# Four RMS norms streamed beside the products that feed them, half of the tokens at a time

**Trace summary.** The page is one execution under the profiler, slowest core; times in us unless marked ns, Lnnn a source line. Parts: engine busy times, 40 slices in busy tenths (PEclk is TensorE's granted clock), DMA queues, the critical chain, the costliest instruction groups (busy, mean ns, idle before and its releaser), DMA issues. The chain is left out here.

```text
span 5163.6 us, 46563 instructions
## 1 busy us (share of the span) xinstructions
PE 4767.3 (92%) x19101; PEld 2426.8 (47%) x19101; DVE 1380.7 (27%) x2610; ACT 1003.7 (19%) x1773; POOL 516.4 (10%) x525
## 2 busy tenths in 40 slices
PE   7999999899999999989999998789989986899997
PEld 3444444344444444434444444344578842344443
DVE  2000000244444444323212100343056724100001
ACT  1000000144444444110000000322222213000001
POOL 0000000032222222200000000100033300000000
PEclk9999999999999999999999999999989988999998
DMA  2111111111111110112222111022111102888886
GB/s 83 37 37 41 41 41 40 38 44 36 36 39 38 35 38 15 37 47 84 74 65 90 53 39 35 18 61 60 33 67 51 60 25 95 317 301 303 307 305 207
DMA packets 334626, 435.39 MB, mean 84 GB/s; under 512 B 61536, under 2 KB 262990, under 8 KB 334416
## 3 DMA queue, kind: packets, MB, share of 16 engines
q1 hardware_dynamic: 328352, 410.40, 24.0%
q0 software_dynamic: 4752, 17.30, 1.4%
q10 hardware_dynamic: 1312, 4.72, 0.2%
HBM read 394.62 MB, written 33.57 MB: 83 GB/s over the span
## 5 line engine op out<-in xcount | busy, mean ns | idle before, releaser
L730 PE MATMUL bank<-hT,ring 128*128 128x512 f32 x1536 | 688.7, 603 | 26.0 <-ACT mix_r L813 14.2
L325 PE MATMUL bank<-hT,ring 128*128 128x512 f32 x1408 | 612.5, 596 | 19.5 <-DVE hT L272 19.5
L349 PE MATMUL bank<-ffn_hidden,ring 128*128 128x512 f32 x1408 | 608.1, 595 | 12.9 <-DMA ring<-in_w_ffn_down 12.0
L334 PE MATMUL bank<-hT,ring 128*128 128x512 f32 x1408 | 607.9, 592 | 0.0
L730 PEld LDWEIGHTS bank<-hT,ring 128*128 128x128 f32 x1536 | 290.8, 193 | 386.8 <-issue 341.7
L325 PEld LDWEIGHTS bank<-hT,ring 128*128 128x128 f32 x1408 | 268.1, 191 | 354.9 <-issue 333.8
L349 PEld LDWEIGHTS bank<-ffn_hidden,ring 128*128 128x128 f32 x1408 | 268.3, 191 | 350.5 <-issue 336.5
L334 PEld LDWEIGHTS bank<-hT,ring 128*128 128x128 f32 x1408 | 267.5, 190 | 336.7 <-issue 336.7
L377 DVE TENSOR_TENSOR ffn_hidden<-bank,temp 128x512 f32<-128x512 f32 x88 | 60.9, 692 | 1067.8 <-PE bank L334 1067.8
L368 ACT ACTIVATE temp<-bank 128x512 f32<-128x512 f32 x88 | 52.5, 597 | 1162.7 <-DVE ffn_hidden L377 594.7
L2376 PE MATMUL bank<-more,hidT 128*128 128x512 f32 x512 | 224.0, 595 | 12.7 <-ACT hidT L2406 12.7
(11 more groups left out here) (387 smaller groups left out, 5192.3 us busy)
## 6 DMA issues: line engine op xcount, KB each, us to landing
ring<-in_w_gate SPq DMA_DIRECT2D x64, 1024.0 KB, 7.1
more<-in_w_up SPq DMA_DIRECT2D x64, 1024.0 KB, 5.4
more<-in_w_down SPq DMA_DIRECT2D x64, 1024.0 KB, 4.9
ring<-in_w_ffn_gu SPq DMA_DIRECT2D x44, 1024.0 KB, 5.1
ring<-in_w_in SPq DMA_DIRECT2D x76, 512.0 KB, 3.8
ring<-in_w_mod SPq DMA_DIRECT2D x24, 1024.0 KB, 5.2
ring<-in_w_ffn_down SPq DMA_DIRECT2D x16, 1024.0 KB, 5.1
ring<-in_w_out SPq DMA_DIRECT2D x8, 1024.0 KB, 5.2
```

Of the source, the lines that this page charges most:

```text
L325: last = T.matmul(k.bank[n][:, :], tile[:, a, c * P:(c + 1) * P], k.hT[:, a, h * HALF:(h + 1) * HALF], start=a == 0, stop=a == KC - 1)
L334: last = T.matmul(k.bank[4 + n % 2][:, :], tile[:, a, c * P:(c + 1) * P], k.hT[:, a, h * HALF:(h + 1) * HALF], start=a == 0, stop=a == KC - 1)
L349: last = T.matmul(k.bank[n][:, :], tile[:, a, c * P:(c + 1) * P], hidden[:, c0 + a, h * HALF:(h + 1) * HALF], start=c0 + a == 0, stop=c0 + ...
L730: last = T.matmul(b[:, :], tile[:, a, :], k.hT[:, a, h * HALF:(h + 1) * HALF], start=a == 0, stop=a == KC - 1)
```

**Timings so far.**

- median of 3 runs: 5167.73 us (5165.71 to 5169.98)
- the profiled execution: time, span: 5165.2 us, 5163.6 us
- PE busy, share of the span: 4767.3 us, 92%
- DVE, ACT, POOL busy: 1380.7, 1003.7, 516.4 us
- from the last addition to the stream, to the first product of the next stage: mix: 970.55 to 1000.34 us
- the same, ffn2: 2235.23 to 2263.14 us
- the same, lat with ctx: 3200.51 to 3265.59 us
- the same, route: 4293.27 to 4335.91 us

**Computes.**

```python
def rms_norm(x, g):
    return x * lax.rsqrt(jnp.mean(x * x, axis=-1, keepdims=True) + EPS) * g

x = x + 0.5 * swiglu(rms_norm(x, norm_ffn1), w_ffn1_gu, w_ffn1_down)      # ffn1
h = rms_norm(x, norm_mix)                                                  # norm "mix"
x = x + mixer(h @ w_in) @ w_out                                            # mix: scan and local attention
x = x + 0.5 * swiglu(rms_norm(x, norm_ffn2), w_ffn2_gu, w_ffn2_down)       # norm "ffn2"
sh1, sc1, gt1, sh2, sc2, gt2 = split(silu(c) @ w_mod + b_mod)
c_in = rms_norm(ctx, norm1_g) * (1 + csc1) + csh1                          # norm "ctx"
a_in = rms_norm(x, norm1_g) * (1 + sc1) + sh1                              # norm "lat"
x = x + gt1 * mix_out(gdn(a_in @ w_in_2, c_in @ w_in_2)) @ w_out_2         # mix2
f = rms_norm(x, norm2_g) * (1 + sc2) + sh2                                 # norm "route"
x = x + gt2 * expert_choice_ffn(f)                                         # 16 experts, then a final norm
```

**Modification.** The four norms "mix", "ffn2", "lat" and "route" are taken apart. Each tile of the product ahead is squared on ScalarE as soon as it is added, and TensorE's sum of it stands in the middle of the next tile (`stream_pe`). The first half's last chunk is tile 14 of 16 (number 13); its root, reciprocal, scalings and shifts follow beside tiles 15 and 16, between their additions (`beside_dve`), and the second half's after the product (`second_half`). The consumers of ffn2, lat and route wait for each chunk of their half, while `mix_pe` still waits for both halves at its start. Four `phase` barriers go. The context rows are loaded behind the end of ffn2 into buffers of their own, and turned, summed and normed between the projections of the first head's q. Output projections take their tiles through 6 banks rather than 8, `PAIRS` goes by halves first, and parts of the modulation and of the router's order move.

```diff
...
-PAIRS = [(c, h) for c in range(WCOL // P) for h in range(NH)]
+PAIRS = [(c, h) for h in range(NH) for c in range(WCOL // P)]
...
+MADE_BY = {"mix": ("x_added", "ffn1"), "ffn2": ("out_added", "mix"), "lat": ("x_added", "ffn2"), "route": ("out_added", "mix2")}
+ADDED = [(h, j * WCOL // P + c) for j in range(D // WCOL) for c, h in PAIRS]
+FIRST_HALF = ADDED.index((0, KC - 1))
+
+
+def sums_of(k, name, h):
+    return k.bank[(4 if MADE_BY[name][0] == "x_added" else 6) + h]
+
+
+def stream_pe(k, name, at):
+    s, T = k.s, k.pe
+    h, c = ADDED[at]
+    T.wait_ge(*s.at("rms_squared", name, h, c))
+    T.matmul(sums_of(k, name, h)[:, :], k.ones[:, :], k.squares[at % 2][:, :], start=c == 0, stop=c == KC - 1
+             ).then_inc(*s.up("rms_summed", name, h, c))
+
+
+def stream_act(k, name, dst, shift=None):
+    s, A = k.s, k.act
+    for at, (h, c) in enumerate(ADDED):
+        A.wait_ge(*s.at(*MADE_BY[name], c * P // WCOL, PAIRS.index((c % (WCOL // P), h))))
+        if at >= 2:
+            A.wait_ge(*s.at("rms_summed", name, *ADDED[at - 2]))
+        A.activation(k.squares[at % 2][:, :], k.xT[:, c, h * HALF:(h + 1) * HALF], ACT.Square
+                     ).then_inc(*s.up("rms_squared", name, h, c))
+        if at == FIRST_HALF:
+            root_act(k, name, 0)
+            if shift is not None:
+                shift_act(k, name, dst, 0, shift)
...
+def root_act(k, name, h):
+    s, A = k.s, k.act
+    A.wait_ge(*s.at("rms_summed", name, h, KC - 1))
+    if h:
+        A.wait_ge(*s.at("rms_inverted", name, 0))
+    A.activation(k.stdev[:, :], sums_of(k, name, h)[:, :], ACT.Sqrt, bias=k.eps[:, :], scale=1.0 / D
+                 ).then_inc(*s.up("rms_rooted", name, h))
...
+def invert_dve(k, name, h):
+    s, V = k.s, k.dve
+    V.wait_ge(*s.at("rms_rooted", name, h))
+    if h:
+        V.wait_ge(*s.at("rms_scaled", name, 0, KC - 1))
+    V.reciprocal(k.inv[:, :], k.stdev[:, :]).then_inc(*s.up("rms_inverted", name, h))
+    V.wait_ge(*s.at("rms_inverted", name, h))
...
+def beside_dve(k, name, gain, n):
+
+    if n == 1:
+        invert_dve(k, name, 0)
+        scale_dve(k, name, k.hT, gain, 0, range(0, KC // 2))
+    elif n == 2:
+        scale_dve(k, name, k.hT, gain, 0, range(KC // 2, KC))
+
+
+def second_half(k, name, gain, shift=None):
+    root_act(k, name, 1)
+    if shift is not None:
+        shift_act(k, name, k.hT, 1, shift)
+    invert_dve(k, name, 1)
+    scale_dve(k, name, k.hT, gain, 1, range(KC))
...
             if i:
                 T.wait_ge(*s.at("gated", name, i - 1, n))
             for a in range(KC):
+                if i == 0 and c == 0:
+                    T.wait_ge(*s.at("rms_scaled", name, h, a))
                 last = T.matmul(k.bank[n][:, :], tile[:, a, c * P:(c + 1) * P], k.hT[:, a, h * HALF:(h + 1) * HALF],
                                 start=a == 0, stop=a == KC - 1)
             last.then_inc(*s.up("gate_full", name, i, n))
@@ -346,6 +431,8 @@
                 if g == 0 and i:
                     T.wait_ge(*s.at("x_added", name, i - 1, n))
                 for a in range(cn):
+                    if g == 2 and a == cn // 2 and 4 * i + n:
+                        stream_pe(k, then, 4 * i + n - 1)
                     last = T.matmul(k.bank[n][:, :], tile[:, a, c * P:(c + 1) * P],
                                     hidden[:, c0 + a, h * HALF:(h + 1) * HALF],
                                     start=c0 + a == 0, stop=c0 + a == NF - 1)
...
                 elif n == 3:
                     last.then_inc(*s.up("down_used", name, i, g))
-        if name == "ffn2" and i:
-            for m in ((MOD_TILES - 4, MOD_TILES - 3), (MOD_TILES - 2,), (MOD_TILES - 1,))[i - 1]:
+        if name == "ffn2" and i < 3:
+            for m in ((MOD_TILES - 4, MOD_TILES - 3), (MOD_TILES - 2,), (MOD_TILES - 1,))[i]:
                 modulate_pe(k, m)
+    stream_pe(k, then, len(ADDED) - 1)
 
 
 def ffn_act(k, name):
...
             x_at = k.xT[:, 2 * i + c, h * HALF:(h + 1) * HALF]
             V.scalar_tensor_tensor(out=x_at, in0=k.bank[n][:, :], scalar=0.5, in1=x_at, op0=ALU.mult, op1=ALU.add
                                    ).then_inc(*s.up("x_added", name, i, n))
+            if i == D // WCOL - 1:
+                beside_dve(k, then, gain, n)
...
+OUT_BANKS = 6
+
+
+def product_pe(k, name, rhs, ready, then):
     s, T = k.s, k.pe
     T.wait_ge(*s.at(*ready))
     for j in range(D // WCOL):
         tile = k.ring[j % 2][:, :].rearrange("q (k n) -> q k n", k=KC)
         T.wait_ge(*s.at(f"ring_in{j % 2}", name, j))
         for n, (c, h) in enumerate(PAIRS):
-            if j >= 2:
-                T.wait_ge(*s.at("out_added", name, j - 2, n))
+            use = 4 * j + n
+            if use >= OUT_BANKS:
+                T.wait_ge(*s.at("out_added", name, (use - OUT_BANKS) // 4, (use - OUT_BANKS) % 4))
             for a in range(KC):
-                last = T.matmul(k.bank[4 * (j % 2) + n][:, :], tile[:, a, c * P:(c + 1) * P],
+                if a == KC // 2 and use:
+                    stream_pe(k, then, use - 1)
+                last = T.matmul(k.bank[use % OUT_BANKS][:, :], tile[:, a, c * P:(c + 1) * P],
                                 rhs(a, slice(h * HALF, (h + 1) * HALF)), start=a == 0, stop=a == KC - 1)
             last.then_inc(*s.up("out_full", name, j, n))
-
-
-def product_dve(k, name, scale):
+    stream_pe(k, then, len(ADDED) - 1)
+
+
+def product_dve(k, name, scale, then, gain):
     s, V = k.s, k.dve
     for j in range(D // WCOL):
         for n, (c, h) in enumerate(PAIRS):
             V.wait_ge(*s.at("out_full", name, j, n))
             x_at = k.xT[:, 2 * j + c, h * HALF:(h + 1) * HALF]
-            V.scalar_tensor_tensor(out=x_at, in0=k.bank[4 * (j % 2) + n][:, :], scalar=scale(2 * j + c), in1=x_at,
+            V.scalar_tensor_tensor(out=x_at, in0=k.bank[(4 * j + n) % OUT_BANKS][:, :], scalar=scale(2 * j + c), in1=x_at,
                                    op0=ALU.mult, op1=ALU.add).then_inc(*s.up("out_added", name, j, n))
+            if j == D // WCOL - 1:
+                beside_dve(k, then, gain, n)
...
+def context_pe(k):
+    s, T = k.s, k.pe
+    T.wait_ge(*s.at("ring_in3", "ctx", NCT - 1))
+    for n in range(NCT):
+        for g in range(2):
+            if n:
+                T.wait_ge(*s.at(("turn_kept_dve", "turn_kept_act")[g], "ctx", n - 1))
+            for c in range(4):
+                last = T.transpose(k.bank[2 + g][:, c * P:(c + 1) * P], k.cRows[n][:, (4 * g + c) * P:(4 * g + c + 1) * P],
+                                   k.ident[:, :])
+            last.then_inc(*s.up("turned", "ctx", n, g))
+
+
+def context_sums_pe(k):
+    s, T = k.s, k.pe
+    for c in range(KC):
+        T.wait_ge(*s.at("rms_squared", "ctx", 0, c))
+        T.matmul(k.bank[3][:, 0:CTX], k.ones[:, :], k.squares[c % 2][:, 0:CTX], start=c == 0, stop=c == KC - 1
+                 ).then_inc(*s.up("rms_summed", "ctx", 0, c))
+
+
+def context_act(k):
+    s, A = k.s, k.act
+    for n in range(NCT):
+        A.wait_ge(*s.at("turned", "ctx", n, 1))
+        A.activation(k.cT[:, 4:8, n * P:(n + 1) * P], k.bank[3][:, :].rearrange("q (k c) -> q k c", k=4), ACT.Copy
+                     ).then_inc(*s.up("turn_kept_act", "ctx", n))
+    for c in range(KC):
+        A.wait_ge(*(s.at("turn_kept_dve", "ctx", NCT - 1) if c < 4 else s.at("turn_kept_act", "ctx", NCT - 1)))
+        if c >= 2:
+            A.wait_ge(*s.at("rms_summed", "ctx", 0, c - 2))
+        A.activation(k.squares[c % 2][:, 0:CTX], k.cT[:, c, :], ACT.Square).then_inc(*s.up("rms_squared", "ctx", 0, c))
+    A.wait_ge(*s.at("rms_summed", "ctx", 0, KC - 1))
+    A.wait_ge(*s.at("rms_inverted", "lat", 1))
+    A.activation(k.stdev[:, 0:CTX], k.bank[3][:, 0:CTX], ACT.Sqrt, bias=k.eps[:, :], scale=1.0 / D
+                 ).then_inc(*s.up("rms_rooted", "ctx", 0))
...
-        project(i, 0)
-        if i == 0:
-            gates2_pe(k)
+        if i:
+            project(i, 0)
+        else:
+            project(0, 0, (0,))
+            gates2_pe(k, 0)
+            context_pe(k)
+            project(0, 0, (1,))
+            gates2_pe(k, 1)
+            context_sums_pe(k)
+            project(0, 0, (2,))
+            gates2_pe(k, 2)
         if i:
             by_rows(i - 1, 2)
...
-    for j in range(3):
-        weights(0, j)
+    weights(0, 0)
+    weights(0, 1)
+    gates2_sp(k)
+    for n in range(NCT):
+        sp.dma_start(k.cRows[n], t["ctx_2"][0].rearrange("(n q) d -> q n d", q=P)[:, n, :]).then_inc(*s.landed("ring_in3", "ctx", n))
+    weights(0, 2)
...
 def route_pe(k):
     s, T = k.s, k.pe
-    T.transpose(k.bank[7][0:KC, 0:P], k.mod[:, GT2:GT2 + KC, 0], k.ident[:, :]).then_inc(*s.up("gcols_turned"))
     T.wait_ge(*s.at("router_in", 1))
     for h in range(NH):
         for a in range(KC):
+            T.wait_ge(*s.at("rms_moved", "route", h, a))
             last = T.matmul(k.bank[4 + h][0:NE, :], k.wr[:, a, :], k.hT[:, a, h * HALF:(h + 1) * HALF],
                             start=a == 0, stop=a == KC - 1)
```

(157 more changed lines are left out.)

11 lines of the change are left out of this document (5 added, 6 removed).

**After the run.** Run time went down by 1.5%.

The kernel after takes 5088.31 us (median of 4 runs, 5087.09 to 5088.94) where the kernel before takes 5168.29 us in the same comparison: a ratio of 0.9845, 95% interval 0.9828 to 0.9862, or 80 us less. The forecast of 5102 us was 14 us too high; 5088.31 lies inside its range of 5088 to 5119 us, 0.3 us from the lower end.

A forecast was written before the change was run, and what follows sets the result against it. TensorE was taken to bound the kernel (92% busy). ffn2 -11 and -1 for clock, mix nothing, lat -31 and route -23, together -66, gave 5102 us, 8 times in 10 between 5088 and 5119.

The forecast's parts named there:

- Four gaps of 27.9 to 65.1 us: TensorE idle 29.8, 27.9, 65.1 and 42.6 us between a product's last addition and the next stage's start.
- Mix, whose consumer waits for both halves, gains nothing: At mix's norm: 29.4 + 11.2 = 40.6 us with the change against 40.1 before, so no gain.
- ffn2 was to gain 11 us: At ffn2's norm: 30.6 us against 41.7, second half hidden behind the first half's two tiles; -11, and -1 for clock.
- lat was to gain 31 us: At lat's norm: projections and gates cover the second half and most context turns; 45 us against 76, -31.
- route was to gain 23 us: At route's norm: logits end earlier after the 14th tile, and the expert stage starts that much earlier; -23.
- its own two terms, 73 and 51: Route's logits end 51 us after the 14th tile with the change, rather than 73.
- The stall in the 16th tile: In the product ahead of a norm: TensorE stalls in the 16th tile for the 15th tile's square, after its late addition (0.69).
- The strongest way to slower: Streamed sums arrive late, TensorE stalls 1.5 us in each of some 60 tiles: +90 on the -66, about 5192 us.
- the forecast of 66: Whole kernel: the predicted changes at ffn2, mix, lat and route, together -66 us.

**Why the prediction was right, and what it left out.**

The main cause of the measured 80 us, and the largest part that was separated, is that TensorE no longer waits while a norm is made: the next stage's products on the first half of the tokens cover the reciprocal, scalings and shifts of the second. Making ffn1, ffn2, lat and route wait for both halves, everything else kept, raised the time from 5088.3 to 5124.2 us, 36 of the 80: about 4 at ffn1, the rest at ffn2, lat and route.

- Four gaps of 27.9 to 65.1 us on TensorE's path, and no work removed: right. TensorE has 19101 instructions before and after. But its busy time also falls, from 4767.3 to 4756.0 us, and for this the forecast had 1 us. The gaps cost clock as well as waiting: in the kernel before, 16 records of sums took 9.03 us in lat's norm, at a granted clock of 0.80, and 7.49 us in ffn2's, at 1.00.
- The sums of a norm cost TensorE 13.7 us wherever they stand, so streaming them earns little by itself: right. With all sums put back behind the product, and the first half's reciprocal and scalings with them, the time was 5100.7 us, 12.4 more than the kernel after, while four norms have 55 us of sums.
- Mix, whose consumer waits for both halves, gains nothing: right, and the clearest sign of the cause. Its norm is streamed like the others and its barrier gone, yet TensorE still waits 10.68 us for the scalings (11.84 before), and mix's start lost 1.6 us against ffn1's.
- ffn2 was to gain 11 us by its first product and 1 in clock. It gained 10.7, and 1.7 in clock: its first 64 records took 29.37 us before and 27.63 after.
- lat was to gain 31 us. From the first product of ffn2 to that of the first head's k the traces differ by 46.0 us, but this contains a 12.0 us wait for weights in ffn2 (below) and its slow restart: before, the first 27 records after it took 14.65 us instead of 27 x 0.43 = 11.6. It also contains the 1.7 us of clock at ffn2's start. Without these 16.8 it is 29.2, so lat is 2 us short of the forecast. Of this, the context's turns and sums between the projections are 6 to 8 us (the time rose to 5094.5 us with them in front).
- route was to gain 23 us (its own two terms, 73 and 51, give 22) and gained 18.4: mis-sized. The stall in the 16th tile was foreseen, its clock was not. TensorE stands there 4.66 us, the granted clock reads 0.76 in that stall and 0.69 over the 7.4 us behind it, and the next 10 records keep TensorE busy for 6.8 us, where 4.3 was counted at 0.43 us a record. The router's 32 records took 15.20 instead of 13.8. These two make 3.9 us.
- The strongest way to slower was that each streamed sum comes late and TensorE stalls 1.5 us in each of some 60 tiles. It did not happen: TensorE waited before 8 of the 64 sums, the last two of each norm, 21.7 us in all, and before none of the other 56.

What the forecast missed beyond these sizes is in its list of what the change touches: "four gaps", and nothing else on the path. Two more stood there.

First, the down product of ffn2 waited 12.0 us for its weights before, a row of the page that the forecast passed over. The modulation's small sums ran on TensorE a pass of the product too late. VectorE stood 75.2 us for them, the modulation load behind VectorE stood in the one transfer queue, and the product's weights stood behind that load. The change moves these sums one pass earlier, since it needs VectorE's additions on time. With this move alone, in the kernel before, the time fell from 5164.8 to 5153.9 us, and the wait was gone. In the two traces the wait and the slow restart behind it are 15.0 us.

Second, the wait chunk by chunk is in `ffn_pe`, which ffn1 uses too, though its norm was not touched otherwise: its first product starts at 57.43 instead of 60.65 us, 3.2 us earlier. It could start no sooner, since the 5.88 us of waiting before it now end with the transfer of its first weights.

The two add 18 us that the forecast did not have; lat, route and mix, which fell short of it by 2, 4.6 and 1.6 us, take 8 back. That is the 10 us by which the two traces differ beyond the forecast of 66; the medians, 80 us apart, show 4 more, which is within the spread of the runs. So the mechanism held, but that the time came out inside the range, by 0.3 us, is luck: without the three shortfalls it would have been below it.

That the forecast gave the barriers no price was nearly right. Three of them put back gave 5092.0 us, 3.7 more than the kernel after and less than the intervals. In the trace each costs about 0.4 us at ffn2 and lat, since TensorE's last sum waits for the last addition and square anyway, and at ffn2 another 1.8 us in clock.

What the single undoings give, 36, 12, 11, 6 and 4 us, adds up to 69 of the 80 us. They need not add up, since one wait can hide behind another, and since the 11 us were measured in the kernel before and the others in the kernel after. The rest was not separated, nor were the 6 banks of the output projections and the new order of the tiles tried alone.

**What to carry to other kernels.**

When a norm stands between two products, order it so that the next product can begin on a part of the rows, and let its first tiles be those of that part. That cover was worth three times as much here (36 us against 12) as moving the norm's squares and sums beside the product ahead. Before forecasting such a change, read every wait of the bottleneck engine in the stages that the diff touches, not only in the gap it aims at: a small instruction moved by one pass can release an engine, through it a shared transfer queue, and through that the bottleneck. Count also the clock: 11 of the 76 us between the two traces were busy time, spent on the same records at a lower clock.

**What the runs showed of the hardware.**

A stall of a few us cost more than its length. The granted clock in stretches of the kernel after around the 4.66 us stall in mix2's output projection (columns: stretch, its length, busy time and instructions of TensorE, its weight loads, VectorE, ScalarE and GpSimd, then the clock as a share of full speed, transfers' share and GB/s):

```profile
4240.00:4244.00 4.00, 3.98 (x10) 1.47 (x8) 3.96 (x6) 1.96 (x3) 0.00 (x0) 1.00 0.00 0
4244.00:4248.60 4.60, 0.00 (x0) 0.00 (x0) 3.31 (x5) 3.98 (x7) 0.00 (x0) 0.76 0.00 0
4248.60:4256.00 7.40, 6.81 (x10) 2.68 (x10) 0.52 (x1) 0.00 (x0) 0.00 (x0) 0.69 0.00 0
4260.80:4276.00 15.20, 15.20 (x33) 3.23 (x33) 6.87 (x9) 6.04 (x9) 0.00 (x0) 0.91 0.00 0
```

The clock is full (2.4 GHz) until the stall, falls within it, and part of the records behind it run at the lower level (1.2 GHz). How much a wait costs varied. Behind a wait of 9.75 us in the kernel before, ffn2's first 64 records took 29.37 us, 1.7 more than the 27.63 at full clock; behind one of 9.68 us in the kernel that waits for both halves they took 30.67, 3.0 more. Short waits were not always free either: behind waits of 1.34 and 1.45 us the clock stayed full in the kernel after, 27.63 us and 0.43 a record, while with three barriers put back, behind waits of 1.34, 1.44 and 0.26 us at the same place, the granted clock fell to 0.66 over 5 us and the records took 29.40. The Trainium skill's page "TensorE: Matmul & The Clock Gate", in its Part 1 on the clock gate, says that idleness throttles the array to 1.2 GHz and that activity releases it to 2.4 GHz; by that rule the trace agrees.

A change of ScalarE's table (the `ACT_TABLE_LOAD` rows of a trace) cost nothing where it had time: the load before the root took 1.28 us and ran while ScalarE waited for the sum. These are rows of the kernel after, at mix's output projection:

```profile
2232.11 0.63 ACT L301 ACTIVATE squares<-xT 128x512 f32<-128x512 f32 x1 [7.10 <-DVE xT L1175]
2232.76 1.28 ACT L314 ACT_TABLE_LOAD   x1
```

The root itself starts at 2235.67 us, released by the sum. The Trainium skill's page "ScalarE: Activation LUTs", section "What ACT_TABLE_LOAD costs", gives about 1283 ns for the load itself, and the 1.28 us here agree.
